# Expert loop: gate and up weights in separate runs of 1024 columns, and all low halves on VectorE

### What does this kernel compute?

```python
D_MODEL = 1024; SEQ = 256; N_EXPERTS = 8; TOP_K = 2; D_FF_EXPERT = 3584

def swiglu(x, w_gate_up, w_down):
    g, u = jnp.split(x @ w_gate_up, 2, axis=-1)
    return (jax.nn.silu(g) * u) @ w_down

def moe_swiglu(x, router_w, router_b, w_gate_up, w_down):
    ...
    for e in range(N_EXPERTS):
        out = out + gates[:, e:e + 1] * swiglu(t, w_gate_up[e], w_down[e]).astype(jnp.float32)
```

### What was edited?

The gate columns of an expert are loaded and multiplied in runs of 1024 columns, and the up columns after them in runs of the same columns (0 to 1023, 1024 to 2047, 2048 to 3071, and a last run of 512). So a chunk of 1 MB holds two row blocks of 1024 columns in place of four row blocks of 256 gate and 256 up columns. A run fills two PSUM banks at once. SiLU and product are done on 512 columns, seven times per expert instead of fourteen, in two buffers instead of four; the transposes of a group come after the next group's gate run. The two gathers for the next expert come together after the last up run, and their high and low parts follow the last transpose. GpSimd takes no low halves in the loop.

```diff
--- before.py
+++ after.py
@@ -60,7 +60,6 @@
 RMS_EPS = 1e-6
 LN_EPS = 1e-5
 FBLK = FF // 256
-EBLK = FE // 256
 MAGIC = 12582912.0
 TWO_PI_A = 6.28125
 TWO_PI_B = 0.0019350051879882812
@@ -169,22 +168,25 @@
     loop = Plan(len(plan.names), plan.part)
     add = loop.add
 
-    def gu(b):
-        add([("gu", b)], [(("egu", b, c), True, None) for c in range(2) for _ in range(2)])
+    def gu(r):
+        _, _, cols = RUNS[r]
+        add([("gu", r, n) for n in range(cols // BLK)],
+            [(("egu", r, c), True, None) for c in range(KD * cols // CHUNK) for _ in range(2)])
 
     def down(k):
         lo, hi = EPIECES[k]
         add([("edn", k, n) for n in range(2)], [(("edn", c), True, None) for c in range(lo, hi) for _ in range(2)])
 
-    gu(0)
-    for b in range(1, EBLK):
-        gu(b)
-        if b % 2 == 0:
-            add([("eT", b // 2 - 1)])
-        if b == EPIECES[0][1] + 1:
+    for i in range(EGRP):
+        gu(2 * i)
+        if i > 0:
+            add([("eT", 2 * i - 2)])
+            add([("eT", 2 * i - 1)])
+        gu(2 * i + 1)
+        if i == 2:
             down(0)
-    add([("eT", EBLK // 2 - 1)])
     add([("gT",)])
+    add([("eT", EJ - 1)])
     down(1)
     for t in range(TT):
         for n in range(2):
@@ -198,6 +200,9 @@
              ("pT", 1), ("pT", 2), ("oT", 1), ("pT", 3), ("oT", 2), ("oT", 3)]
 FPIECE_END = (4, 8, 11)
 EPIECES = ((0, 8), (8, 14))
+RUNS = [(g, c0, cols) for c0, cols in ((0, 1024), (1024, 1024), (2048, 1024), (3072, 512)) for g in range(2)]
+EGRP = len(RUNS) // 2
+EJ = FE // BLK
 TRUNK, EXPERT = make_plan()
 PLAN, LOOP = TRUNK.names, EXPERT.names
 AT = {name: i for i, name in enumerate(PLAN)}
@@ -212,7 +217,7 @@
 AHEAD_H = 4
 assert EC % RAW_E == 0 and EH % HSLOTS == 0
 
-ELOW = ["pool" if u // 2 % 4 == 3 else "dve" for u in range(EH)]
+ELOW = ["dve"] * EH
 SPLIT_AT = [n for n, ch in enumerate(CHUNKS) if ch[1]]
 LOW_COUNT = {}
 for _who in ("dve", "pool"):
@@ -327,6 +332,8 @@
         fa = Area()
         sil = fa.cut(4 * 256).rearrange("p (b n) -> p b n", b=4)
         h1 = fa.cut(4 * 256).rearrange("p (b n) -> p b n", b=4)
+        sil_e = sil.rearrange("p (j b) n -> p j (b n)", j=2)
+        h1e = h1.rearrange("p (j b) n -> p j (b n)", j=2)
         xTf = fa.cut(KD * T).rearrange("p (k n) -> p k n", k=KD)
         fa.at = max(fa.at, xa.at)
         tri = fa.cut(P)
@@ -564,10 +571,14 @@
             if kind == "c":
                 _, name, l, n0 = src
                 return 8, [(0, tiles(a[name][l])[:, :, n0:n0 + 256])]
-            if kind in ("fgu", "egu"):
+            if kind == "egu":
+                _, r, c = src
+                g, c0, cols = RUNS[r]
+                k = CHUNK // cols
+                return k, [(0, tiles(a["moe_w_gate_up"][0, e])[:, k * c:k * c + k, g * FE + c0:g * FE + c0 + cols])]
+            if kind == "fgu":
                 _, b, c = src
-                w, f = (a["ffn_w_gate_up"][0], FF) if kind == "fgu" else (a["moe_w_gate_up"][0, e], FE)
-                return 4, [(256 * g, tiles(w)[:, 4 * c:4 * c + 4, g * f + 256 * b:g * f + 256 * b + 256])
+                return 4, [(256 * g, tiles(a["ffn_w_gate_up"][0])[:, 4 * c:4 * c + 4, g * FF + 256 * b:g * FF + 256 * b + 256])
                            for g in range(2)]
             c = src[1]
             w = a["ffn_w_down"][0] if kind == "fdn" else a["moe_w_down"][0, e]
@@ -1037,32 +1048,36 @@
                     return half_hi[:, u % HSLOTS, :], half_lo[:, u % HSLOTS, :], ECHUNKS[u][3]
 
                 for name in LOOP:
-                    if name[0] == "gu":
-                        b = name[1]
-                        if b == 0:
+                    if name[0] == "gu" and name[2] == 0:
+                        r = name[1]
+                        _, _, cols = RUNS[r]
+                        if r == 0:
                             pe.wait_ge(xg_lo_ready, it * 2 + 2)
-                        o = lbegin(name)
-                        for c in range(4):
+                        os = [lbegin(("gu", r, n)) for n in range(cols // BLK)]
+                        per = HALF // cols
+                        for c in range(KD // per):
                             w_h, w_l, done = loaded()
-                            for k in range(2):
-                                kk = 2 * c + k
-                                w = slice(k * BLK, (k + 1) * BLK)
-                                ins = three(o, xg_hi[:, kk, :], xg_lo[:, kk, :], w_h[:, w], w_l[:, w], kk == 0,
-                                            kk == KD - 1)
-                            ins.then_inc(part_done if done[0] == "part" else mm_done, 1)
-                        if b == EBLK - 1:
-
+                            for k in range(per):
+                                kk = per * c + k
+                                for n, o in enumerate(os):
+                                    w = slice(k * cols + n * BLK, k * cols + (n + 1) * BLK)
+                                    ins = three(o, xg_hi[:, kk, :], xg_lo[:, kk, :], w_h[:, w], w_l[:, w], kk == 0,
+                                                kk == KD - 1)
+                                    if kk == KD - 1:
+                                        ins.then_inc(mm_done, 1)
+                            if done[0] == "part":
+                                ins.then_inc(part_done, 1)
+                        if r == len(RUNS) - 1:
                             pe.wait_ge(pick_ready, it + 2)
                             pe.wait_ge(ga_read, it * 2 + 2)
-                            gather(0)
+                            for i in range(2):
+                                gather(i)
                     elif name[0] == "eT":
                         i = name[1]
                         o = lbegin(name)
-                        pe.wait_ge(h1_ready, it * EBLK + (h1_0 + 2 * i + 2))
-                        for b in range(2):
-                            for f in range(2):
-                                ins = pe.transpose(o[:, (2 * b + f) * P:(2 * b + f + 1) * P],
-                                                   h1[:, (2 * i + b) % 4, f * P:(f + 1) * P], ident[:, :])
+                        pe.wait_ge(h1_ready, it * EJ + (h1_0 + i + 1))
+                        for f in range(4):
+                            ins = pe.transpose(o[:, f * P:(f + 1) * P], h1e[:, i % 2, f * P:(f + 1) * P], ident[:, :])
                         ins.then_inc(mm_done, 1)
                     elif name[0] == "gT":
                         o = lbegin(name)
@@ -1076,7 +1091,7 @@
                         os = [lbegin(("edn", piece, n)) for n in range(2)]
                         for f in range(2 * (hi - lo)):
                             if f % 4 == 0:
-                                pe.wait_ge(a_lo_ready, it * (EBLK // 2) + (a_0 + (lo // 2 + f // 4 + 1)))
+                                pe.wait_ge(a_lo_ready, it * EJ + (a_0 + (lo // 2 + f // 4 + 1)))
                             w_h, w_l, done = loaded()
                             stop = f == 2 * (hi - lo) - 1
                             for n in range(2):
@@ -1086,8 +1101,6 @@
                                     ins.then_inc(mm_done, 1)
                             if done[0] == "part":
                                 ins.then_inc(part_done, 1)
-                        if piece == 1:
-                            gather(1)
                     elif name[0] == "add":
                         _, t, n = name
                         o = lbegin(name)
@@ -1329,7 +1342,7 @@
                 xg_high(i)
             act.wait_ge(over_ready, 1)
             most = act.value_load(over[0:1, 0:1], min_val=0, max_val=T)
-            h1_0, a_0 = 2 * FBLK, FBLK + L * H
+            sil_0, h1_0 = 2 * FBLK, 2 * FBLK
 
             def expert(it):
                 nxt = [HSLOTS]
@@ -1346,31 +1359,29 @@
 
                 for name in LOOP:
                     i = LAT[name]
-                    if name[0] == "gu":
-                        b = name[1]
-                        act.wait_ge(h1_ready, it * EBLK + (h1_0 + b - 3))
+                    if name[0] == "gu" and RUNS[name[1]][0] == 0:
+                        j = name[1] + name[2]
                         o = lresult(name)
-                        nc.scalar.activation(sil[:, b % 4, :], o[:, 0:256], ACT.Silu).then_inc(sil_ready, 1)
+                        act.wait_ge(h1_ready, it * EJ + (h1_0 + max(0, j - 1)))
+                        nc.scalar.activation(sil_e[:, j % 2, :], o[:, 0:512], ACT.Silu).then_inc(sil_ready, 1)
+                        act.wait_ge(sil_ready, it * EJ + (sil_0 + j + 1))
+                        act.sem_inc(bank_free[i % RING_BANKS], 1)
                     elif name[0] == "eT":
                         o = lresult(name)
                         j = name[1]
                         f = 4 * j if 2 * j < EPIECES[0][1] else 4 * j - 2 * EPIECES[1][0]
                         nc.scalar.activation(e_hi[:, f:f + 4, :].rearrange("p f n -> p (f n)"), o[:, 0:512],
```

(47 more changed lines are left out.)

### What does the profiler show before the change?

How to read it: one execution, slowest core, us unless ns; L and a number is a source line. 1 busy time by engine, 2 the same in 40 slices (tenths; PEclk the granted TensorE clock), 3 DMA queues, 4 the chain that set the end, 5 groups by cost and what they waited for, 6 DMA issues and landing times.

```text
span 2103.4 us, 27579 instructions
## 1 busy us (share of the span) xinstructions
PE 1858.9 (88%) x8555; PEld 1487.6 (71%) x8555; DVE 1699.1 (81%) x1830; ACT 1117.0 (53%) x1334; POOL 963.2 (46%) x838
## 2 busy tenths in 40 slices
PE   6768778999988887898999999999999999899996
PEld 6546557788876565687777777777777777677774
DVE  6799983455566998734898999989999899899997
ACT  4212234344342223343676776767767677677674
POOL 4855543299202545342443553534435345344442
PEclk9888889999999888998999999999999999999999
DMA  7223343346543323445798999999989999899994
GB/s 214 81 82 98 101 141 123 126 161 199 182 140 120 100 81 120 131 150 160 252 360 293 337 336 295 356 323 314 362 268 357 337 299 361 276 353 338 295 363 149
DMA packets 355167, 480.42 MB, mean 228 GB/s; under 512 B 11628, under 2 KB 295684, under 8 KB 355092
## 3 DMA queue, kind: packets, MB, share of 16 engines
q1 hardware_dynamic: 353536, 476.10, 67.5%
q0 software_dynamic: 736, 2.13, 0.4%
q10 hardware_dynamic: 820, 1.26, 0.2%
HBM read 478.40 MB, written 1.05 MB: 228 GB/s over the span
## 4 chain that ended last, share of the span: by engine, by line
DVE 38%; PE 33%; issue 18%; POOL 6%; ACT 3%; DVEq 1%; DMA 1%; ACTq 0%; POOLq 0%; SPq 0%
DVE w_lo L642 18%; PE ps L726 9%; PE ps L727 8%; PE ps L728 8%; DVE arena L498 3%; DVE w_lo L621 2%; DVE arena L1926 2%; DVE a_lo L1934 1%; DVE arena L1629 1%; PE ps L729 1%; PE ps L730 1%; PE ps L731 1%; POOL w_lo L621 1%; DVE h L1959 1%; DVE arena L1913 1%
## 5 line engine op out<-in xcount | busy, mean ns | idle before, releaser
L726 PE MATMUL ps<-w_hi,x_hi 128*128 128x512 f32 x1264 | 521.0, 412 | 106.3 <-DVE w_lo L621 43.5
L727 PE MATMUL ps<-w_lo,x_hi 128*128 128x512 f32 x1264 | 504.2, 399 | 0.0
L728 PE MATMUL ps<-w_hi,x_lo 128*128 128x512 f32 x1264 | 504.2, 399 | 0.0
L726 PEld LDWEIGHTS ps<-w_hi,x_hi 128*128 128x128 f32 x1264 | 245.5, 194 | 182.8 <-DVE w_lo L621 46.8
L642 DVE TENSOR_TENSOR w_lo<-ring,w_hi 128x1024 fp32r<-128x1024 f32 x230 | 332.7, 1500 | 11.1 <-DVE a_lo L1934 5.2
L639 ACT ACTIVATE w_hi<-ring 128x1024 fp32r<-128x1024 f32 x288 | 290.4, 1054 | 40.7 <-PE ps L728 38.0
L618 ACT ACTIVATE w_hi<-ring 128x2048 fp32r<-128x2048 f32 x97 | 185.5, 1914 | 215.5 <-PE ps L728 144.2
L726 PE MATMUL ps<-w_hi,a_hi 128*128 128x512 f32 x696 | 280.9, 404 | 19.7 <-DVE w_lo L642 12.2
L642 DVE TENSOR_TENSOR w_lo<-trigT,w_hi 128x1024 fp32r<-128x1024 f32 x160 | 277.8, 1783 | 7.1 <-DVE arena L1926 3.6
L642 POOL TENSOR_TENSOR w_lo<-ring,w_hi 128x1024 fp32r<-128x1024 f32 x64 | 201.7, 3172 | 177.5 <-ACT w_hi L639 177.5
L728 PEld LDWEIGHTS ps<-w_hi,x_lo 128*128 128x128 f32 x1264 | 244.4, 193 | 53.9
(11 more groups left out here) (276 smaller groups left out, 2957.0 us busy)
## 6 DMA issues: line engine op xcount, KB each, us to landing
ring<-in_moe_w_gate_up SPq DMA_DIRECT2D x214, 512.0 KB
trigT<-in_moe_w_gate_up SPq DMA_DIRECT2D x112, 512.0 KB
trigT<-in_moe_w_down SPq DMA_DIRECT2D x40, 1024.0 KB
ring<-in_moe_w_down SPq DMA_DIRECT2D x40, 1024.0 KB
memT<-in_moe_w_gate_up SPq DMA_DIRECT2D x64, 512.0 KB
v<-in_moe_w_gate_up SPq DMA_DIRECT2D x64, 512.0 KB
ring<-in_w_in SPq DMA_DIRECT2D x28, 1024.0 KB
ring<-in_ffn_w_gate_up SPq DMA_DIRECT2D x44, 512.0 KB
```

The costliest lines, as they stand in the source:

```text
L726: pe.matmul(o, hi, w_h, start=start, stop=False)
L727: pe.matmul(o, hi, w_l, start=False, stop=False)
L728: return pe.matmul(o, lo, w_h, start=False, stop=stop)
```

### What were the times without the change?

| | before |
|---|---|
| median of 3 runs | 2105.66 us |
| profiled execution | 2103.4 us |
| TensorE busy | 1858.9 us (88%) |
| VectorE busy | 1699.1 us (81%) |
| ScalarE busy | 1117.0 us (53%) |
| GpSimd busy | 963.2 us (46%) |
| DMA, mean over the span | 228 GB/s, 480.42 MB |
| low half on VectorE, from `ring`, mean | 1500 ns |
| low half on GpSimd, from `ring`, mean | 3172 ns |

### What happened to the run time?

Faster: a run takes 2.3% less time than it did.

The changed kernel takes 2056.18 us (median of 4 runs, 2054.85 to 2056.73) against 2105.55 us before: a ratio of 0.9765, with an interval of 0.9751 to 0.9778, or 49.4 us less. The forecast was 2048 us, between 2022 and 2080.

What follows compares the result with a forecast made beforehand. The prediction took TensorE to bound the changed kernel at about 128 us per expert. Regaining 8 x 7.25 = 58 us from 2105.66, with nothing for the untouched trunk, gave 2048 us, between 2022 and 2080.

Steps and rivals of the forecast that it cites:

- GpSimd's subtracts slowed VectorE's: In the expert loop, a VectorE low half takes 1.22 us alone and up to 3.43 us beside a GpSimd one.
- TensorE sets the pace: In the expert loop, TensorE would bound the changed kernel at about 128 us per expert, its busy time before the change.
- the idle time that comes back: TensorE's idle time in each expert, about 7.25 us, all regained: 8 x 7.25 = 58 us off the kernel.
- the first expert and everything outside the loop: One 7.25 us share of the 8 x 7.25 us sum, with nothing for the untouched trunk.
- VectorE's load: With all 84 low halves per expert on VectorE, its work would be about 119 us against 124 before.
- The DMA step: Expert weight loads: 4 KB pieces for 1 KB ones should make 44 MB take less than 126 us at 349 GB/s.
- The way to the other side: VectorE, in order with all 84 halves, stalls TensorE at waits: 137 us per expert, 2120 us; chance of slower 0.06.

### Why was the prediction right, and where it missed?

**The main cause, as forecast: GpSimd's subtracts slowed VectorE's.** The prediction said that a low half on VectorE costs 1.22 us alone and up to 3.43 us beside one of GpSimd's, so that giving all of them to VectorE would lower its load. It did: with only the low halves moved to VectorE, the kernel took 2059.42 us against 2105.43 us (a ratio of 0.9777), which is 46.0 of the whole change's 49.4 us. In the kernel before, between 1137 and 2010 us, VectorE had 109 slow low halves (1.8 to 3.4 us); each began while a GpSimd one was under way and ended 1.08 to 1.09 us after it. With the whole change the mean low half fell from 1.68 to 1.22 us, and VectorE's busy time per expert from 124.3 to 112.9 us although it does 84 halves instead of 64. With 20 subtracts per expert added on GpSimd that nobody waits for, the changed kernel went from 2056 to 2237 us. That GpSimd's halves were themselves late is not the cause: in the loop before the change TensorE never waited for one. The Trainium skill's page "GPSIMD Engine Reference", section 1. Specifications, says that GpSimd's SBUF interfaces are shared with VectorE and that there is contention with VectorE instructions that have two SBUF inputs; a low half is such an instruction, and the traces agree (1.22 us alone, 3.43 us beside GpSimd).

**TensorE sets the pace, and the gain is its idle time: right.** It said that TensorE idles 7.25 us of the 135.2 us of an expert, and that all of this comes back: 58 us. An expert now takes 127.5 or 129.1 us, on average 128.6, against a forecast of 128. The waits for VectorE's low halves, 5.0 us per expert before, are gone. VectorE now has some 16 us of slack in each expert (112.9 of 128.6 us busy).

**The term that was mis-sized: the idle time that comes back.** It gave 7.25 us per expert; measured were 6.6. Three things make the 6.6. The wait for the last down product ahead of the adds grew from 1.3 to 2.5 us, so waits fell by 4.7 us (7.2 to 2.5) and not by 7.25. At the end of six of eight experts TensorE's clock then fell for the adds, shown below, for 1.7 us more each time, or some 1.2 us per expert. Against this, TensorE's busy time itself fell, from 127.95 to 124.97 us in an expert without that fall; 0.5 us of it are the transposes (4.24 to 3.70 us). The rest wasn't isolated; part of it is likely the same waits again, since the start of a wait is hidden behind the matmul that still counts as busy: told by the weight loads, the waits for VectorE's low halves were 8.8 us per expert and not 5.0. Seven experts at 6.6 us make 46 of the 49.4 us, so the first expert and everything outside the loop brought only about 3 us where 7.25 were counted; that is the other half of the 8.6 us that were forecast too much. In the profiles, the first expert's adds start 4.0 us earlier (1137.9 to 1133.9 us), and what follows the last expert's start of the adds is 1.4 us longer.

**VectorE's load: the sum was right, the comparison was not.** The prediction added up 119 us of VectorE work per expert and set it beside the 124 us that VectorE was busy before. But 119 is a sum of instruction durations, and 124 is busy time, in which neighbours that overlap by some 0.06 us count once (in the kernel after, 258 low halves of 1219 ns make 315 us, and VectorE is busy 298.6 us with them). Durations add up to 129.2 us per expert before and 119.4 after; busy time is 124.3 before and 112.9 after. So like with like the load fell by 9.8 or 11.4 us and not by 5. Apart from the low halves, the selection steps of 128 columns had been slowed too, to 1414 ns on average before, against about 346 ns after.

**The DMA step was beside the point.** The prediction counted it as room that 4 KB pieces move faster than 1 KB ones. They do (410 against 349 GB/s), but the changed kernel with 1 KB pieces for 24 of the 28 gate and up chunks took 2057.16 us against 2056.18. Before the change, too, the loads waited for buffers to be freed by the subtracts, and no engine waited for a load. The Trainium skill's page "DMA: Bandwidth & Descriptors", section Specifications, puts the smallest transfer for line rate at 512 B; the trace disagrees, since 1 KB pieces, which also came in transfers of half the size, ran 15% below 4 KB ones (349 against 410 GB/s), and the measurement decides.

**The way to the other side did not happen.** It was that VectorE, in order and with all 84 halves, would stall TensorE at each wait, for 2120 us. VectorE's slack of 16 us per expert is the answer: the trace after has no wait of TensorE for a low half in an expert. With only the low halves moved, and blocks of 256 columns as before, a little of it is there: one such wait per expert, 1.6 to 3.9 us long.

### What carries over to other kernels?

A helper engine that takes a quarter of the work can cost more than it carries: compare the minimum and the maximum of the same instruction on the main engine, and what the long ones cost times their count, before splitting work with it. Here 20 of 84 subtracts given to GpSimd cost the other 64 about 29 us (0.46 us each), more than the 24 us that the 20 take on VectorE. And look at which wait ends last before paying for longer DMA pieces: a stream that is faster on average than its reader, with buffers to run ahead, gains nothing.

### What did the runs show of the hardware that was not expected?

TensorE's granted clock fell to half for a few microseconds at the end of some experts of the changed kernel. Windows of it (TensorE busy, clock, DMA share, GB/s), around the adds of two experts:

```profile
1392.00:1395.80 3.80, 3.66 (x9) 1.00 1.02 420
...
1515.00:1519.50 4.50, 2.10 (x10) 1.00 1.01 360
...
1521.00:1524.50 3.50, 3.50 (x8) 0.64 0.96 393
1525.00:1529.00 4.00, 4.00 (x19) 1.00 0.01 2
```

The add matmuls of line 1110 in these two experts (minimum, median and maximum in ns):

```profile
L1110 PE MATMUL ps<-arena x8: 592/592/697, 1392.1 to 1395.2; 128*128 128x512 f32 x8
...
L1110 PE MATMUL ps<-arena x8: 592/878/1061, 1519.6 to 1524.4; 128*128 128x512 f32 x8
```

In both experts TensorE had been busy for over 100 us and then waited 2.5 us for the last down product. In the first the adds ran at full clock, 2.4 GHz, and took 3.70 us; in the second they ran mostly at the lower level, 1.2 GHz (granted 0.64 of full over the stretch), and took 5.40 us, and the clock was back at full when the next expert's matmuls ran. It happened in six of eight experts. Before the change, with a wait of 1.3 us there, all eight had the adds at full clock (median 592 ns), and so had the kernel with the low halves alone moved, which waits 0.3 us there.

The length of the wait does not decide it alone. With a quarter of the low halves back on GpSimd in the changed kernel, the wait there was 3.0 us and the clock fell at two of eight adds. With the added GpSimd subtracts it was 3.3 to 3.4 us, and the clock fell at all eight. The kernel with the low halves alone moved has its long waits elsewhere, for a low half: after one of 3.9 and one of 2.1 us TensorE ran its weight matmuls at the lower level for a few microseconds (granted 0.50 from 1536 to 1540 us), and after another of 3.2 us it did not.

The effects of the wider runs and of GpSimd's share of the subtracts do not add up: with both, the kernel took 2184.6 us, where the narrow blocks with the same share took 2105.5 us, and the wide runs without it 2056.2 us. What makes the two together so slow stays open.

VectorE's slow low halves did not share the time with GpSimd's; they lasted as if they waited them out. The 109 that began while a GpSimd one was under way took up to 3446 ns and ended 1.08 to 1.09 us after it. The 58 that had begun first kept their 1.2 us.
